# Latent attention: key and value products ahead of the query products, and heads turned two to a bank

### What does this kernel compute?

```python
def apply_rope(t, cos, sin):
    half = t.shape[-1] // 2
    t1 = t[..., :half].astype(jnp.float32)
    t2 = t[..., half:].astype(jnp.float32)
    return jnp.concatenate([t1 * cos - t2 * sin, t1 * sin + t2 * cos], axis=-1).astype(t.dtype)

def mla_mixer(c_q, c_kv, k_rope_raw, q_norm_g, w_uq, kv_norm_g, w_ukv, cos, sin):
    q = (rms_norm(c_q, q_norm_g) @ w_uq).reshape(B, S, M_HEADS, M_NOPE + M_ROPE)
    q_rope = apply_rope(q[..., M_NOPE:], cos[:, :, None], sin[:, :, None])
    kv = (rms_norm(c_kv, kv_norm_g) @ w_ukv).reshape(B, S, M_HEADS, M_NOPE + M_V)
    k_nope, v = kv[..., :M_NOPE], kv[..., M_NOPE:]
    k_rope = apply_rope(k_rope_raw, cos, sin)
    # causal softmax((q_nope k_nope + q_rope k_rope) * scale) @ v, per head
...
def hybrid_layer(x, mod, norm_g, ...):
    shift, scale, gate = jnp.split(mod, 3, axis=-1)
    h = rms_norm(x, norm_g) * (1 + scale[:, None]) + shift[:, None]
    a_qkv, a_z, m_cq, m_ckv, m_kr, m_z, merge = jnp.split(h @ w_in, SPLIT_IDX, axis=-1)
    y_a = dilated_mixer(a_qkv, rel_bias) * jax.nn.silu(a_z)
    y_m = mla_mixer(m_cq, m_ckv, m_kr, ...) * jax.nn.silu(m_z)
    g_a, g_m = jnp.split(jax.nn.sigmoid(merge), 2, axis=-1)
    return x + gate[:, None] * ((g_a * (y_a @ w_out_a) + g_m * (y_m @ w_out_b)) @ w_o)
```

### What was edited?

Key and value weights come ahead of the query weights in the stream. Their banks are read by ScalarE (first tile) and VectorE (second tile); the SiLU of half the output gate comes behind ScalarE's part. Heads are turned in pairs, two to a bank of 512 columns, and copied in one operation: keys and two query pairs by ScalarE, six query pairs by VectorE. Four pairs of keys are turned among the query products. Queries are rotated in two batches of 8 heads, both token tiles at once. In the first layer the load of the next layer's modulation columns moves from the end of the input products to the merge; the wait for their row in memory stays where it was.

```diff
@@ -244,6 +244,8 @@
     latents_normed, key_ropes_in = sig("latents_normed"), sig("rotated_keys_spread")
     latents_turned, latents_copied = sig("latents_turned"), sig("turned_latents_on_chip")
     roped = sig("queries_rotated")
+    key_turned, query_turned = sig("pair_of_keys_turned"), sig("pair_of_queries_turned")
+    key_turns_out, query_turns_out = sig("pair_of_turned_keys_on_chip"), sig("pair_of_turned_queries_on_chip")
     mix_ready, mix_turned, mix_copied = sig("mix_of_tile_ready"), sig("mix_turned"), sig("turned_mix_on_chip")
     columns_turned, columns_ready = sig("gate_columns_turned"), sig("gate_columns_on_chip")
     sigmoid_ready = sig("output_sigmoid_ready")
@@ -2876,7 +2878,8 @@
             read_both(act, rmz, lambda g, half, b: act.activation(mz[:, 4 * g + 2 * half:4 * g + 2 * half + 2, :], two(b),
                                                                   ACT.Silu))
             if mod:
-                load_mod_cols(act, 1)
+
+                act.wait_ge(mod_stored.sem, 16 * (layer + 2))
 
         turned_at = 4 * layer
 
@@ -2939,7 +2942,7 @@
         place[0] = at_phase
         vm = sb([P, NT, LA_W], name="la_v")
         merge_at = place[0]
-        qkT = sb([LA_QK, 2, LA_H, T], name="la_qkT")
+        qkT = sb([LA_QK, 2, LA_H, T], name="la_kqT")
         tokens_at = place[0]
         qk = sb([P, NT, LA_H, LA_QK], name="la_q_or_k")
         tmp = sb([P, 4, LA_H, HALF_ROPE], name="rope_parts")
@@ -2947,14 +2950,23 @@
             [(out_gate[:, :], row(a["mod_scratch"][layer][2 * D:], P, D))]
             + ([(final_gain[:, :], row(a["final_norm_g_2"], P, D))] if layer == DEPTH - 1 else []))
 
+        rukv = weights.add([(a["w_ukv_2"][layer], 0, P, 1)], 0, 512, 4)
         ruq = weights.add([(a["w_uq_2"][layer], 0, P, 2)], 0, 384, 4)
-        rukv = weights.add([(a["w_ukv_2"][layer], 0, P, 1)], 0, 512, 4)
 
         k_tok = mg[:, 4:2 * KD, :].rearrange("p (t a) n -> p t (a n)", t=NT).rearrange("p t (h d) -> p t h d", h=LA_H)
-        turns = [(k_tok, 1, h) for h in range(LA_H)] + [(qk, 0, h) for h in range(LA_H)]
-        m0, mo0 = moved.claim(len(turns)), moved_out.claim(len(turns))
-        kr, qr = key_ropes_in.claim(1), roped.claim(1)
-        last_uq, last_ukv = ruq.first + ruq.count - 1, rukv.first + rukv.count - 1
+        PAIRS = LA_H // 2
+        early, late = range(PAIRS // 2), range(PAIRS // 2, PAIRS)
+        k_turned, q_turned = key_turned.claim(PAIRS), query_turned.claim(PAIRS)
+        kr, qr = key_ropes_in.claim(1), roped.claim(2)
+        last_ukv = rukv.first + rukv.count - 1
+
+        def slot_banks(g):
+            slot = (ruq.first + g) % RING
+            return 2 * slot, 2 * slot + 1
+        banks_of = {"k": (6, 7) * 4, "q": slot_banks(1) + slot_banks(2) + slot_banks(3) + (6, 7)}
+        order = [("k", j) for j in early] + [("q", j) for j in early] + [("k", j) for j in late] + [("q", j) for j in late]
+        on_scalar = {("k", j) for j in range(PAIRS)} | {("q", 5), ("q", 7)}
+        k_out, q_out = key_turns_out.claim(PAIRS), query_turns_out.claim(PAIRS)
 
         ends = {}
 
@@ -2970,7 +2982,7 @@
             pe.wait_ge(biased.sem, ends["biased"])
             pe.wait_ge(copied.sem, ends["copied"])
             beside_read(pe)
-            for n in range(ruq.first, ruq.first + ruq.count):
+            def halves(run, n, operand, after_half=lambda: None):
 
                 pe.wait_ge(landed[n % RING].sem, (n // RING + 1) * 32)
                 for t in range(NT):
@@ -2979,28 +2991,49 @@
                     if 2 * (n % RING) + t == 1:
 
                         pe.wait_ge(gated.sem, ends["gated"])
-                    for o, l, r, first, end in half_products(bank(n % RING, t), ruq, n % RING, t, "tokens",
-                                                             lambda k: latT[:, k, :], None):
+                    for o, l, r, first, end in half_products(bank(n % RING, t), run, n % RING, t, "tokens", operand, None):
                         last = pe.matmul(o, l, r, start=first, stop=end)
                     last.then_inc(half_done[t].sem, 1)
+                    after_half()
+
+            def turn(kind, j):
+                b = banks_of[kind][j]
+                if kind == "k" and j == 0:
+
+                    pe.wait_ge(key_ropes_in.sem, kr + 1)
+                    for half in range(2):
+
+                        pe.wait_ge(bank_read[last_ukv % RING][half].sem, last_ukv // RING + 1)
+                if kind == "k" and j >= 2:
+
+                    pe.wait_ge(key_turns_out.sem, k_out + j - 1)
+                if kind == "q":
+
+                    pe.wait_ge(roped.sem, qr + (1 if j in early else 2))
+                    if b >= 6:
+
+                        pe.wait_ge(key_turns_out.sem, k_out + PAIRS - 1 + b - 6)
+                    else:
+                        n = ruq.first + 1 + j // 2
+
+                        pe.wait_ge(bank_read[n % RING][j % 2].sem, n // RING + 1)
+                tok = k_tok if kind == "k" else qk
+                for i in range(2):
+                    for t in range(NT):
+                        last = pe.transpose(psum[0:LA_QK, b, i * T + t * P:i * T + (t + 1) * P], tok[:, t, 2 * j + i, :],
+                                            ident[:, :])
+                last.then_inc((key_turned if kind == "k" else query_turned).sem, 1)
+            for n in range(rukv.first, rukv.first + rukv.count):
+                halves(rukv, n, lambda k: latT[:, 2, :])
 
             pe.wait_ge(gated.sem, ends["gated"])
-            product(pe, [(rukv, "tokens", lambda k: latT[:, 2, :], None)])
-
-            pe.wait_ge(key_ropes_in.sem, kr + 1)
-            for half in range(2):
-
-                pe.wait_ge(bank_read[last_ukv % RING][half].sem, last_ukv // RING + 1)
-            for j, (tok, i, h) in enumerate(turns):
-                if j == LA_H:
-
-                    pe.wait_ge(roped.sem, qr + 1)
-                if j >= 8:
-
-                    pe.wait_ge(moved_out.sem, mo0 + j - 7)
-                for t in range(NT):
-                    last = pe.transpose(psum[0:LA_QK, j % 8, t * P:(t + 1) * P], tok[:, t, h, :], ident[:, :])
-                last.then_inc(moved.sem, 1)
+            halves(ruq, ruq.first, lambda k: latT[:, k, :])
+            ahead = iter(early)
+            for n in range(ruq.first + 1, ruq.first + ruq.count - 1):
+                halves(ruq, n, lambda k: latT[:, k, :], lambda: turn("k", next(ahead)))
+            halves(ruq, ruq.first + ruq.count - 1, lambda k: latT[:, k, :])
+            for kind, j in order[PAIRS // 2:]:
+                turn(kind, j)
 
         def read_q(copy, t):
             return lambda g, b: copy(qk[:, t, bass.ds(g * 4, 4), :], b[:, 0:384].rearrange("p (h d) -> p h d", h=4))
@@ -3012,21 +3045,31 @@
                 return copy(vm[:, t, at(g, 256)].rearrange("p (h d) -> p h d", h=4), b4[:, :, LA_NOPE:])
             return fn
 
-        def copy_turn(eng, copy, j):
-            tok, i, h = turns[j]
-
-            eng.wait_ge(moved.sem, m0 + j + 1)
-            copy(qkT[:, i, h, :], psum[0:LA_QK, j % 8, 0:T]).then_inc(moved_out.sem, 1)
+        def copy_turn(eng, copy, kind, j):
+            turned_, base, out_ = (key_turned, k_turned, key_turns_out) if kind == "k" else (query_turned, q_turned,
+                                                                                              query_turns_out)
+            eng.wait_ge(turned_.sem, base + j + 1)
+            copy(qkT[:, int(kind == "q"), 2 * j:2 * j + 2, :], two(psum[0:LA_QK, banks_of[kind][j], :])).then_inc(out_.sem, 1)
 
         def scalar(act):
             load_latent(act)
             beside_read(act)
+
+            act.wait_ge(gated.sem, ends["gated"])
+            read_out(act, 0, rukv, split(act.copy, 0))
             act.activation(mz[:, 4:KD, :], mz[:, 4:KD, :], ACT.Silu)
 
-            act.wait_ge(gated.sem, ends["gated"])
-            read_out(act, 0, ruq, read_q(act.copy, 0))
-            read_out(act, 0, rukv, split(act.copy, 0))
-            read_out(act, 1, rukv, split(act.copy, 1))
+            for g in range(ruq.count):
+                n = ruq.first + g
+
+                act.wait_ge(half_done[0].sem, n + 1)
+                read_q(act.copy, 0)(g, bank(n % RING, 0)).then_inc(bank_read[n % RING][0].sem, 1)
+                if 0 < g < ruq.count - 1:
+                    for j in (2 * g - 2, 2 * g - 1):
+                        copy_turn(act, act.copy, "k", j)
+            for kind, j in order[PAIRS // 2:]:
+                if (kind, j) in on_scalar:
+                    copy_turn(act, act.copy, kind, j)
             act.wait_ge(params_in.sem, need_latent)
 
         def vector(dve):
@@ -3034,18 +3077,31 @@
             for t in range(NT):
                 ins = dve.tensor_copy(k_tok[:, t, :, LA_NOPE:], rp[:, t, :].unsqueeze(1).to_broadcast([P, LA_H, LA_ROPE]))
             ins.then_inc(key_ropes_in.sem, 1)
-            read_out(dve, 1, ruq, read_q(dve.tensor_copy, 1))
-            for half in range(2):
-
```

(38 more changed lines are left out.)

### What does the profiler show before the change?

How to read it: one execution, slowest core, us unless ns; L and a number is a source line. 1 busy time by engine, 2 the same in 40 slices (tenths; PEclk the granted TensorE clock), 3 DMA queues, 4 the chain that set the end, 5 groups by cost and what they waited for, 6 DMA issues and landing times.

```text
span 2457.0 us, 28582 instructions
## 1 busy us (share of the span) xinstructions
PE 1985.4 (81%) x10551; PEld 1120.4 (46%) x10551; DVE 1369.5 (56%) x3382; ACT 713.6 (29%) x2041; POOL 602.0 (25%) x527
## 2 busy tenths in 40 slices
PE   7998778566878865877876665669999999999998
PEld 5655444111432421442431111126876784887686
DVE  4556856767777467687577866442433422014433
ACT  1122322333362323363333333220023320003330
POOL 0002433444343334433345444420000000000000
PEclk8998999777988888988887768679999999999999
DMA  7636999999999999999999999985732243540432
GB/s 267 225 140 244 402 409 413 419 421 421 418 419 403 415 418 420 417 412 417 412 421 404 421 421 421 418 346 201 279 124 93 90 150 120 179 164 18 147 104 85
DMA packets 186424, 744.49 MB, mean 303 GB/s; under 512 B 26327, under 2 KB 41711, under 8 KB 120745
## 3 DMA queue, kind: packets, MB, share of 16 engines
q0 software_dynamic: 73728, 536.90, 52.9%
q1 hardware_dynamic: 99572, 201.82, 22.8%
q10 hardware_dynamic: 12984, 3.94, 0.7%
HBM read 741.49 MB, written 1.12 MB: 302 GB/s over the span
## 4 chain that ended last, share of the span: by engine, by line
PE 42%; DMA 36%; DVE 11%; ACT 4%; issue 4%; PEld 3%; PEldq 0%; POOL 0%; DVEq 0%; SPq 0%; ACTq 0%; POOLq 0%
DMA expert_rows<-in_peer_uv,expert_ids 34%; PE psum L322 11%; PE psum L2156 6%; PE psum L3340 6%; DVE expert_rows L2256 4%; PE psum L2832 3%; PEld psum L3095 3%; PE psum L1840 3%; PE psum L3356 2%; ACT coefs_on_diagonal L2573 1%; PE psum L3165 1%; DMA first_modulation_weights<-in_w_ada 1%; PE psum L3387 1%; PE psum L2005 1%; PE psum L3374 1%
## 5 line engine op out<-in xcount | busy, mean ns | idle before, releaser
L2156 PE MATMUL psum<-expert_rows,coefs_on_diagonal 64*64 64x512 f32 x4096 | 683.6, 779 | 415.7 <-ACT coefs_on_diagonal L2573 415.4
L2256 DVE SCALAR_TENSOR_TENSOR expert_rows<-expert_rows,x 128x1024 f32<-128x1024 f32 x512 | 627.2, 1226 | 408.7 <-DMA expert_rows<-in_peer_uv,expert_ids 401.8
L2736 POOL DMA_INDIRECT expert_rows<-in_peer_uv,expert_ids x512 | 598.0, 1168 | 1016.5 <-PE psum L2156 758.0
L2156 PEld LDWEIGHTS psum<-expert_rows,coefs_on_diagonal 64*64 64x64 f32 x4096 | 148.8, 160 | 808.8 <-ACT coefs_on_diagonal L2573 609.0
L2563 ACT ACTIVATE gelu_dots<-dots 128x2 f32<-128x2 f32 x256 | 52.1, 204 | 879.2 <-DVE expert_rows L2256 874.1
L322 PE MATMUL psum<-xT,ring 128*128 128x256 f32 (+1 forms) x1264 | 277.6, 381 | 2.4 <-DMA ring<-in_mlstm_w_in 2.4
L322 PEld LDWEIGHTS psum<-xT,ring 128*128 128x128 f32 (+1 forms) x1264 | 238.0, 189 | 44.3 <-issue 12.0
L2573 ACT ACTIVATE coefs_on_diagonal<-ident,coefs 128x128 f32<-128x128 f32 x512 | 177.5, 393 | 8.3
L1840 PEld LDWEIGHTS psum<-xT,ring 128*128 128x128 f32 (+1 forms) x1088 | 130.9, 185 | 79.8 <-issue 79.8
L3340 PE MATMUL psum<-xT,ring 128*128 128x256 f32 x640 | 151.8, 389 | 0.0
L1840 PE MATMUL psum<-xT,ring 128*128 128x128 f32 (+1 forms) x1088 | 150.4, 290 | 0.0
(11 more groups left out here) (436 smaller groups left out, 2019.3 us busy)
## 6 DMA issues: line engine op xcount, KB each, us to landing
ring<-in_w_in SPq DMA_DIRECT2D x64, 1024.0 KB
ring<-in_peer_w_q SPq DMA_DIRECT2D x24, 1024.0 KB
first_modulation_weights<-in_w_ada SPq DMA_DIRECT2D x12, 1024.0 KB, 7.2
ring<-in_w_out SPq DMA_DIRECT2D x12, 1024.0 KB
ring<-in_w_ada SPq DMA_DIRECT2D x12, 1024.0 KB
expert_rows<-in_peer_uv,expert_ids POOLq DMA_INDIRECT x512
ring<-in_rglru_w_in SPq DMA_DIRECT2D x8, 1024.0 KB
ring<-in_w_out_b SPq DMA_DIRECT2D x8, 1024.0 KB
```

Of the source, the lines that this page charges most:

```text
L2156: last = pe.matmul(psum[64 * half:64 * half + 64, 2 * t + m, :], diag[tokens, n % DIAGS, tokens], rows[tokens, at_, D + half * 512:D + (ha ...
L2256: dve.scalar_tensor_tensor(out=rows[:, at_, 0:D], in0=rows[:, at_, 0:D], scalar=1.0, in1=x[:, n // TILE % NT, :], op0=ALU.mult, op1=ALU.mu ...
L2736: pool_.indirect_dma_start(out=rows[:, n % ROWS, :], out_offset=None, in_=table, in_offset=bass.IndirectOffsetOnAxis(ap=ids[:, at_:at_ + 1 ...
```

### How long did it take before?

| | before |
|---|---|
| median of three runs | 2456.66 us |
| profiled execution | 2458.8 us, span 2457.0 us |
| TensorE matmul busy | 1985.4 us (81%) |
| VectorE busy | 1369.5 us (56%) |
| ScalarE busy | 713.6 us (29%) |
| GpSimd busy | 602.0 us (25%) |

### Faster or slower?

New time over old: 0.9941, so faster.

The changed kernel took 2444.45 us (median of five runs, 2442.80 to 2445.08) beside 2455.79 us for the kernel before (five runs, 2454.86 to 2461.45). The ratio on record is 0.9941 with an interval of 0.9929 to 0.9952: 14.5 us less, and between 11.8 and 17.4. It is not the quotient of these two medians, which lie 11.3 us apart; two other sets, of 26 and 17 runs of the kernel before, had medians of 2457.55 and 2458.61 us, which are 13.1 and 14.2 us above the changed kernel's. The forecast was 9.1 us less; the direction was right and the size too small. The profiled execution took 2442.8 us, with a span of 2441.0 us against 2457.0 before.

The account below looks back on a forecast made before the run. The projection stage was taken as a chain ending in VectorE's copies: 31.45 to some 26.6 us, 4.8 less a layer, 9.6 for two, about half a microsecond given back for semaphores. Forecast 2447.6 us, range 2443.5 to 2453.0.

Parts of the forecast that it names:

- The sum for the stage: Projection stage of the latent mixer, each layer: 26.6 us after the change instead of 31.45, so 4.8 less.
- 17.3 us of products: Projection stage: key and value products first, 6.9 us, then the query products, 10.4 us.
- the last query product: Projection stage: with four key pairs turned among the queries, 1.8 us, it ends at about 19.1 us.
- The terms given for the end of the rotation: Projection stage, VectorE: after 19.1 us, its half copied (0.56), then six operations of 0.42 to 0.46 us, reaching 22.7.
- VectorE ends the stage: Stage end: VectorE's six double copies, about 0.6 us each, end at 26.3, ScalarE's six and TensorE's last turns beside them.
- weight loads keep ahead: Projection stage: each weight load has more than three microseconds before its products are due.
- the first one: Opening step: the change acts in the projection stage, once in each layer, while TensorE holds its full granted clock.
- a risk: First layer's merge: column transfers may queue behind weight loads up to 17.00 us, delaying next layer's gains; about 2464 us.

### Why was the prediction too small?

The main cause of the 14.5 us is the shorter projection stage of the latent mixer, 4.73 and 4.27 us in the two layers by the traces, 9.0 together, as the 9.1 us forecast. What the forecast lacked came on top: 3.4 us because TensorE's clock no longer falls behind the wait at the end of that stage, and some 2.7 us at the start of the first layer's dilated attention. These are 15.1 us in one pair of traces; the clock did not fall at these places in every trace, so the two smaller parts vary.

- **The sum for the stage was right.** It was forecast at 26.6 us from 31.45: 17.3 us of products and 1.8 of key turns among them, then VectorE's last read, second rotation and six copies. It took 26.72 and 27.19 us. By its steps, the last query product was to end at 19.1 us, the rotation at 22.7 and the copies at 26.3; in the first layer they ended at 19.5, 22.9 and 26.6. The terms given for the end of the rotation add up to 22.4, not 22.7. VectorE ends the stage, as forecast: the chain of waits runs through the last rotation and the six copies. That weight loads keep ahead held but for 0.48 us in the second layer, where the last group of key and value products waited for its weights.
- **The copies are what must be shared.** With ScalarE taking half of the single copies in the old order the kernel took 0.9967 of the time before, 8.1 us less, the full clock behind the stage among them; with all copies behind the query products back on VectorE in the new order it took 0.9988, and the stages, 31.41 and 32.35 us, were as long as before or longer. In that run the new order gained nothing while one engine had the rotation and all the copies behind it. In the first layer, where the clock stayed up, sharing brought 3.67 of the 4.73 us, and order, pairs and batches the last 1.06; apart from each other those three were not tried.
- **The step that failed was the first one, that the change acts in the projection stage alone, while TensorE holds its full clock.** It held it within the stage, and the forecast let the gain end there: the clock behind the stage stood at nothing in the sum. The trace of the kernel before said otherwise, right behind the stage: a clock of 0.50 to 0.66 at the start of the latent attention, after 2.27 us without work, twelve side products of 3.98 and 4.44 us where they take 2.75, and 16.45 us to the first gated values instead of 14.76. Behind the changed kernel's waits of 1.51 and 1.50 us the clock did not fall in either layer, and 1.69 us each were gained, 3.4 together. That it is the clock and not the neighbouring loads is shown by one run: with 18 idle turns filling the wait in the kernel before, and no work taken away, these attentions too took 14.76 us and the kernel 0.9987 of its time (0.9977 to 0.9998). The Trainium skill, in "TensorE: Matmul & The Clock Gate", section "HAM oscillation — how this bites in real kernels", shows a kernel whose waits for transfers between groups of matmuls bring TensorE back to half its clock, so that the next group starts slowly, and advises a loop that keeps it busy. By that rule a wait is paid twice, and the trace agrees, at 2.27 us of wait and 1.69 behind it, though the waits of that example are longer.
- **The load of the modulation columns was seen only as a risk.** The sum had nothing for its leaving its old place. The forecast feared that, moved to the merge, it would come late, for a time of 2464 us. It did not: from the first gated values of the first layer's latent attention to the second layer's stage both kernels take 350.4 us. But where it was before, it held up a meeting: ScalarE issued for 2.36 us (0.41 and 1.95), the attention began 2.84 us after the first turn of the latents instead of 1.75, and the clock fell behind that wait as well. Moved alone in the kernel before, it gave a ratio of 0.9988 (0.9976 to 1.0000) and 2.74 us in the trace. Put back into the changed kernel it cost 0.35 us in the trace, as the issue was shorter there and the clock stayed up; the kernel took 2444.54 us, a ratio of 0.9952 (0.9938 to 0.9966), which is too wide to tell 0.35 us from the 2.8 that it was expected to cost. How much of the gain is the move's thus depends on the rest of the change, and no run shows it clear of the noise; why the issue takes 1.95 us beside loads of query weights and 1.23 beside those of keys and values was not tried. The Trainium skill, in "DMA: Bandwidth & Descriptors", section "Issuing engines are not separate DMA queues", calls an engine's time to start transfers usually small beside the transfer; here it was 2.36 us on the way to a meeting of all engines.

### What carries over to other kernels?

A wait of TensorE at a meeting costs what it lasts and may cost nearly as much again behind it (here 2.27 us and 1.69): read the granted clock of the first microseconds after every such wait, not only of the stage that is changed. Where one engine has a run of copies at the end of a stage, share them first with the engine that is idle there; here reordering gained nothing in the stage as long as one engine's copies set its end. A small load that an engine issues just ahead of a meeting is worth trying behind it: by the traces that was 1.1 us in the old order and 0.35 in the new.

### What did the runs show of the hardware?

The clock did not fall each time after a wait of the same length; these counts are of seven traces, one of each kernel. Behind the 2.27 us at the end of the old stage it fell in three of four cases (twice in the kernel before, once of two with the columns moved alone). Behind 2.0 to 2.2 us ahead of the first dilated attention it fell in the kernel before (2.02 us) and in the one that filled only the wait at the end of the stage (2.17 us), and did not in the one with shared copies (2.07 us). In the middle of the old stage it fell in two of eight cases. Behind waits of 3.96 and 3.97 us, in the new order with the last copies on VectorE, it fell both times. Behind the changed kernel's waits of 1.51 us and less it fell in none of these places. But it also fell behind shorter ones: late in the first layer's dilated attention, where all seven traces have waits of 0.45, 0.65 and 0.57 us close behind each other, it fell in one, again the new order with the last copies on VectorE; there 24 products took 3.85 us instead of 2.17. Where TensorE set the pace a fall cost about 1.7 us, and in one case 3.2 (17.98 us to the first gated values instead of 14.76); in the middle of the old stage with VectorE's copies behind it, it cost 0.6 (a stage of 32.03 us instead of 31.45).
